# The order of weight units in a streamed hybrid block: memory keys from tile 22, every second tile

**Profile.** How to read it: one execution, slowest core, us unless ns; L and a number is a source line. 1 busy time by engine, 2 the same in 40 slices (tenths; PEclk the granted TensorE clock), 3 DMA queues, 4 the chain that set the end, 5 groups by cost and what they waited for, 6 DMA issues and landing times.

```text
span 692.4 us, 7025 instructions; the slowest of 8 cores (687.6 to 692.4 us)
## 1 busy us (share of the span) xinstructions
PE 615.7 (89%) x3030; PEld 239.1 (35%) x3030; DVE 128.7 (19%) x194; ACT 78.4 (11%) x139; POOL 147.9 (21%) x200
## 2 busy tenths in 40 slices
PE   1899979999999999999999999999994599975665
PEld 0233323333333334433443445533431333321133
DVE  3010003050070200100000000004069391201100
ACT  1030002000200051200002122212100000100000
POOL 4203030000293100032000111039547451000000
PEclk9999998888888889999999999999999699999999
DMA  8999999999999999999999999999999999999995
GB/s 263 331 344 342 341 328 335 346 342 339 340 333 341 340 345 338 298 303 325 339 344 340 337 339 338 343 342 338 339 333 341 343 346 334 334 340 343 342 342 179
DMA packets 32415, 229.32 MB, mean 331 GB/s; under 512 B 4048, under 2 KB 4336, under 8 KB 4992
## 3 DMA queue, kind: packets, MB, share of 16 engines
q1 hardware_dynamic: 31392, 226.96, 96.6%
q10 hardware_dynamic: 992, 1.91, 1.0%
HBM read 228.58 MB, written 0.27 MB: 331 GB/s over the span
## 4 chain that ended last, share of the span: by engine, by line
PE 72%; DMA 21%; DVE 3%; POOL 2%; issue 1%; SPq 1%; ACT 0%; POOLq 0%; DVEq 0%
PE acc L586 33%; PE acc L620 19%; DMA raw<-in_stream 16%; PE acc L599 4%; DMA raw<-in_w_out 4%; PE side L692 2%; PE acc L603 2%; DVE own_w L1298 2%; PE side L729 2%; PE acc L609 2%; PE acc L593 1%; PE side L720 1%; PE acc L816 1%; PE acc L578 1%; SPq L515 1%
## 5 line engine op out<-in xcount | busy, mean ns | idle before, releaser
L586 PE MATMUL acc<-raw,xs_prm 128*64 128x512 f32 x960 | 242.7, 645 | 17.7 <-DMA raw<-in_stream 10.7
L586 PEld LDWEIGHTS acc<-raw,xs_prm 128*64 128x64 f32 x960 | 66.3, 145 | 160.8 <-issue 139.2
L620 PE MATMUL acc<-raw,m_cols 128*128 128x512 f32 x128 | 65.2, 657 | 2.9 <-DMA raw<-in_stream 2.9
L620 PE MATMUL acc<-raw,x_own 128*128 128x512 f32 x96 | 51.1, 629 | 0.0
L620 PEld LDWEIGHTS acc<-raw,m_cols 128*128 128x128 f32 x128 | 24.9, 205 | 41.0 <-issue 40.0
L620 PE MATMUL acc<-raw,x_lo 128*128 128x512 f32 x64 | 37.0, 663 | 0.0
L1416 POOL TENSOR_TENSOR tab<-decay,cosines 128x512 f32<-128x512 f32 x4 | 5.1, 1263 | 131.7 <-PE side L720 86.4
L599 PE MATMUL acc<-raw,xs_prm 128*64 128x512 f32 x128 | 31.9, 608 | 0.0
L430 POOL TENSOR_SCALAR stat<-stat 128x2 f32<-128x2 f32 (+2 forms) x5 | 1.0, 196 | 134.1 <-DVE stat L1212 85.8
L1298 DVE TENSOR_TENSOR_SCAN own_w<-ssm_par,own_z 128x64 f32<-128x64 f32 x64 | 26.7, 492 | 2.6 <-POOL own_z L1497 2.6
L620 PEld LDWEIGHTS acc<-raw,x_own 128*128 128x128 f32 x96 | 18.5, 199 | 23.5 <-issue 23.3
(11 more groups left out here) (286 smaller groups left out, 533.0 us busy)
## 6 DMA issues: line engine op xcount, KB each, us to landing
raw<-in_stream SPq DMA_DIRECT2D x204, 1024.0 KB, 18.7
raw<-in_w_out SPq DMA_DIRECT2D x7, 1024.0 KB, 28.4
mem_rows<-in_mem SPq DMA_DIRECT2D x1, 2048.0 KB, 18.8
x_rest<-in_x_rest_t SPq DMA_DIRECT2D x1, 1536.0 KB, 31.3
bc<-in_ssm_bc ACTq DMA_DIRECT2D x1, 1024.0 KB, 11.3
raw<-in_w_out SPq DMA_DIRECT2D x2, 512.0 KB, 28.5
xs_prm<-in_x_own_t SPq DMA_DIRECT2D x1, 697.0 KB, 6.3
bias<-line_dram ACTq DMA_DIRECT2D x2, 256.0 KB, 10.7
```

The source lines that it names most:

```text
L586: last = pe.matmul(acc[half[h], g.banks[0], :], y[:, i, :], w[h], start=first, stop=final and not g.gate)
L620: last = pe.matmul(acc[:, b, :], a, w[k], start=kt == 0, stop=kt == g.kts - 1)
```

**Timings so far.**

| | before |
|---|---|
| time, median of 3 runs | 691.01 us (690.99 to 691.53) |
| profiled execution, its own time | 694.3 us |
| span in the profile, slowest core | 692.4 us (all cores 687.6 to 692.4) |
| TensorE matmul busy | 615.7 us (89%) |
| VectorE, ScalarE, GpSimd busy | 128.7, 78.4, 147.9 us |
| DMA | 229.32 MB, mean 331 GB/s |

**Reference program.**

```python
xn, memn = rmsnorm(x, norm_g), rmsnorm(mem, mem_norm_g)          # x, mem: 256 x 2048
(s_u, s_z, c_h, c_b, c_c, c_z, a_q, a_k, a_v, a_z, m_q, m_z) = split(xn @ w_in)
# memory branch
km, vm = split(memn @ w_mem_kv)                                   # 2048 x 2048
probs = softmax(rmsnorm(m_q, q_g) @ rmsnorm(km, k_g).T * MEM_HD ** -0.5)
y_mem = (probs @ vm) * silu(m_z)
# ssm branch (u feeds a state-space scan), convolution branch, windowed attention branch
y_ssm = ssm_branch(s_u, ...) * silu(s_z)
...
for bi, yb in enumerate((y_ssm, y_conv, y_att, y_mem)):
    merged += sigmoid(xn @ w_merge[bi] + b_merge[bi]) * (yb @ w_branch[bi])
out = x + merged @ w_out
```

**Patch.** The strings that fix the order of the units are replaced. By unit (two to a tile), the key units ran from unit 12 to 95 (tiles 6 to 47), two to each eleven units; they now run from unit 44 to 104 (tiles 22 to 52), one to each four. The units of `u` ran from unit 100 to 212 (tiles 50 to 106); they now run from unit 108 to 212 (tiles 54 to 106). Before, their middle part was one in ten units and the next one in seven; now it is one in seven, then one in eight. The number of units, of bytes and of instructions stays, and the order from tile 109 on is as it was. The steps of the memory attention that are counted from the keys' end come five tiles later.

```diff
-FIRST = 12
-HEAVY_BEATS = "hlllllhllll" * 8
-WIDE_BEATS = "wlllll" * 5 + "wlllllllll" * 4 + "wllllll" * 6 + "wlllll"
+FIRST = 44
+HEAVY_BEATS = "hlll" * 16
+WIDE_BEATS = "wlllll" * 5 + "wllllll" * 6 + "wlllllll" * 4 + "wlllll"
 MIDDLE_BEATS = "mlll" * 8
```

**Effect.** Change in run time: +0.37%.

| | before | after |
|---|---|---|
| time, median of 14 runs | 691.6 us (690.99 to 693.19) | 694.22 us (692.25 to 696.11) |
| ratio, 95% interval | | 1.0037 (1.0027 to 1.0048) |
| profiled execution, its own time | 694.3 us | 695.54 us |
| span, slowest core (all cores) | 692.4 us (687.6 to 692.4) | 693.5 us (685.9 to 693.5) |

Slower by 0.37%, some 2.6 us. The forecast was 704 us, 13 us more than before: right in direction, five times too large.

A forecast was written before the change was run, and what follows sets the result against it. The prediction took the weight stream, and behind it TensorE, to bound the kernel. Four later key units add 13 us, u's units 2.7, a recovering clock gives back some 3: 691 + 13 = 704 us, 80% between 696 and 712.

The forecast's parts named there:

- The prices: TensorE time per unit: a key unit 3.5 to 3.6 us at full clock, 4.42 at the lower; a light unit 0.90 and 1.09.
- The count: By tile 32, 5 key units done instead of 9; four more after it, each 3.3 us dearer than a light unit: +13 us.
- Any lag added before the dip of the stream costs time in full: Before about 280 us, where TensorE's lag had used up the ten buffers and the stream fell to 281 GB/s, losing some 3.5 us.
- A core that keeps its clock pays too: The core that kept its clock, at 323 GB/s in the same stretch, was to lose about 8 to 10 us.
- The units of `u`: Tighter units of u before tile 88 put one more unit ahead of it: +2.7 us.
- Each added unit is paid at the low clock: After tile 32 or so, each of four more key units costs 3.3 us over a light unit at the low clock.
- a recovering clock: A clock that recovers while the added key and u units run gives back some 3 us.
- one way to a time that isn't slower: Idle TensorE to tile 22 keeps all cores' clock from 0.81; some 28 us of TensorE time return, about 688 us; faster 0.08.

**Why the prediction was wrong in size: the clock did not stay as it was.**

**The main cause.** The change moves the memory keys' units, about four times as dear for TensorE as a light unit (3.6 us against 0.9), to a later and denser place. They do make TensorE late, and on the chip of the comparison the lateness was for the most part paid by a higher granted clock. From 97 to 280 us the slowest core had 0.83 before and 0.90 after, its pair partner 0.91 and the other six cores 0.93 to 0.95 after, where six of eight had 0.82 or 0.83 before. 183 us x (0.90 / 0.83 - 1) is 15 us of TensorE's work got back on the slowest core, an estimate. What was left of the lag showed in the weight stream at 280 to 340 us, 302 GB/s on the slowest core after against 313 on the slowest before and 336 on the quickest core after, and came out as 694.22 us against 691.6. The forecast of 704 us had taken the low clock as given.

**Step by step.**

- The prices: a key unit takes 3.5 to 3.6 us of TensorE at full clock and 4.42 at the lower. Held: the chain of waits after the change shows 3.63 and 4.42 us.
- The count: four more key units than before come after the moment at which TensorE last waited and its clock fell, 13 us at 3.3 us each. The count was too small. That moment lies nearer tile 28 than 31, as 3.5 MB of other inputs share the stream. In the trace eight key units stood behind 105 us before and fourteen after: six more, 20 us by the same price. That alone would have put the forecast higher.
- Any lag added before the dip of the stream costs time in full. Held for the most part, where there is a dip. With about a fifth more TensorE work added between tiles 24 and 80, full-clock cores took 703.3 us with the old order and 724.45 with the new, 21 us apart, some 7 of them from a larger load.
- A core that keeps its clock pays too, 8 to 10 us. This failed. Where the clock was near full from 97 to 280 us, on another chip, the two orders took 692.5 and 692.3 us: lag that the ten buffers hold costs nothing.
- The units of `u`, one more of them ahead of tile 88, add 2.7 us. Not seen apart: with that part of the change alone, cores near full clock took 693.0 us against 693.15, and at a low clock it was not measured.
- Each added unit is paid at the low clock. This is the step that made the forecast miss. It took the 0.81 of the kernel before as a given of that stretch of time and used it for a kernel whose TensorE is a third idle ahead of it. The sum allowed a gain of 3 us from a recovering clock; it was about 15. This error and the count pull opposite ways, so it was luck that the forecast was off by only 10 us. With both put right the sum is 691 + 20 + 3 - 15 = 699 us, and the 5 us that are left to the measured 694 stay unexplained.
- The forecast named one way to a time that isn't slower: the idle stretch keeps the clock up on all cores. That is half of what happened: the clock rose, but not to 1.0, and the time stopped 2.6 us above. It was given too little weight, 0.13 for faster and level together: the two cores that kept a full clock in the kernel before had shown that the low clock was no property of the order of units.
- With the idle stretch before tile 22 filled by repeated products, on another chip, the four cores at 0.83 or 0.84 from 97 to 280 us ended at 701.8 to 704.5 us and the four at 0.98 to 1.00, in the same execution, at 684.8 to 688.3; that execution took 706.5 us where the kernel before mostly took 694 to 696. So at the low clock the new order costs about what was forecast; the changed kernel itself, without the filling, was never seen at it.

**What stays open** is why the clock was higher. The light stretch ahead of the keys is one suspect, and the filled kernel fits it, but the filled and the unfilled kernel were never seen side by side on a chip where the clock from 97 to 280 us is low. The order of key and light units behind it is the other candidate. Nor is it shown why the clock was lower than before from 340 to 640 us (0.93 to 0.97 over the cores, where the kernel before had 0.97 or 0.98).

The Trainium skill (TensorE: Matmul & The Clock Gate, section "Seeing it yourself") describes a peak-current limiter that takes "the whole die" to 13/16 of the clock, 0.8125. The level agrees with the 0.81 of these traces. The extent doesn't: in the kernel before, cores 0 and 1 fell to 0.81 at 112 us and cores 2 and 3 of the same die stayed at 1.00, so what was measured here goes by pairs of cores.

**What to carry to other kernels.**

A granted clock below full is a result of the run and not a constant of a stretch of the kernel: price a change that moves TensorE's work at both levels, and give each a chance. Where a queue of buffers hides a late engine, count the lag in units of work behind the last moment at which that engine waited for data. What the buffers and the engine's own waits can take in is free, and what goes beyond comes out in the time: here 37 us of added work cost the old order 11 us, and 44 us cost the denser order 32. And look at the spread of clock over the cores of the profile of before: if some cores keep the full clock with the same instructions, the low one can vanish, or come back elsewhere.

**What the hardware did that was not expected.**

The granted clock has its own history in each pair of cores. The first columns are the stretch in us and TensorE's busy time, the last three the clock, the DMA share and GB/s. In the kernel before it went from 1.00 to 0.81 at 108 to 112 us and back to 1.00 at 268 us on core 1, while TensorE was as busy after the return as before it; core 2, same instructions, stayed near 1.00 (0.99 from 97 to 280 us):

```profile
112.00:116.00 4.00, 4.00 (x13) 1.25 (x13) 2.90 (x1) 0.00 (x0) 0.00 (x0) 0.81 1.01 342
264.00:268.00 4.00, 4.00 (x17) 1.88 (x17) 0.88 (x2) 0.00 (x0) 0.00 (x0) 0.81 0.99 350
268.00:272.00 4.00, 4.00 (x20) 1.93 (x18) 0.00 (x0) 0.38 (x2) 0.00 (x0) 1.00 1.02 342
```

```profile
112.00:116.00 4.00, 4.00 (x16) 1.29 (x16) 3.16 (x1) 0.00 (x0) 0.00 (x0) 1.00 1.00 350
```

After the change it went up and down within microseconds instead, 0.81 at 152 to 156 us and 0.99 at 156 to 160 on core 6, with no wait of TensorE between:

```profile
152.00:156.00 4.00, 4.00 (x14) 0.88 (x12) 0.00 (x0) 0.00 (x0) 0.00 (x0) 0.81 0.99 365
156.00:160.00 4.00, 4.00 (x12) 1.62 (x12) 0.00 (x0) 0.00 (x0) 0.00 (x0) 0.99 0.98 332
```

In the profiled executions on two other chips the clock was 0.97 or more from 97 to 280 us, and the low stretch, where there was one, came later. In the old order with about a fifth more TensorE work between tiles 24 and 80, core 0 was at 0.81 from 400 to 500 us and its stream fell to 284 GB/s, where core 4 of the same execution, at full clock, kept 337:

```profile
400.00:500.00 100.00, 100.00 (x472) 44.54 (x470) 3.81 (x5) 17.14 (x24) 17.42 (x24) 0.81 0.92 284
```

```profile
400.00:500.00 100.00, 100.00 (x626) 45.80 (x626) 10.94 (x13) 22.68 (x45) 35.07 (x39) 1.00 1.00 337
```

That is (337 - 284) / 337 x 100 = 16 us. So it matters where the low clock falls, and not only how long it lasts: this core, with a mean clock of 0.942, ended 21 us behind core 4, while core 0 of the kernel before without the load, with 0.937, ended 2 us behind the full-clock cores of its execution. The loaded kernel has more work to do, so the two are not a clean pair.
